# Sums of squares: four squares added on POOL ahead of each product with ones, instead of two

**Profiler page.** One profiled execution on the slowest core, in us unless ns is written; L12 is line 12 of the kernel. 1 busy time (PEld: TensorE's weight loads), 2 busy tenths in 40 slices (PEclk: granted clock), 3 DMA queues, 4 the chain that ended last, 5 costly groups with the idle time before them and its releaser, 6 DMA issues. The chain is left out here.

```text
span 4445.8 us, 51677 instructions
## 1 busy us (share of the span) xinstructions
PE 4031.7 (91%) x20694; PEld 3142.7 (71%) x20694; DVE 2167.2 (49%) x3353; ACT 1301.5 (29%) x2259; POOL 506.4 (11%) x597
## 2 busy tenths in 40 slices
PE   7989999897999979898988799799976999998997
PEld 5878655664777769785656699677744778887875
DVE  3577655423111155676553433475565365554444
ACT  3234533222111132344333233311344211112232
POOL 1000111102212210002111111200102100000011
PEclk8999999997999989998999899899887999999999
DMA  6000000337766641000012799312001211112111
GB/s 247 33 20 1 16 1 1 139 155 314 260 249 236 210 173 39 15 1 16 1 67 107 273 337 346 106 48 86 21 1 53 76 43 48 48 48 82 50 57 57
DMA packets 73878, 453.30 MB, mean 102 GB/s; under 512 B 8000, under 2 KB 12624, under 8 KB 57680
## 3 DMA queue, kind: packets, MB, share of 16 engines
q1 hardware_dynamic: 56960, 389.73, 23.2%
q0 software_dynamic: 13088, 47.19, 3.9%
q10 hardware_dynamic: 3632, 13.63, 0.8%
HBM read 394.95 MB, written 55.57 MB: 101 GB/s over the span
## 5 line engine op out<-in xcount | busy, mean ns | idle before, releaser
L2290 PEld LDWEIGHTS psum<-words,words 128*128 128x128 f32 x4096 | 514.6, 192 | 10.4 <-issue 9.1
L2290 PE MATMUL psum<-words,words 128*128 128x160 f32 (+1 forms) x4096 | 515.9, 289 | 1.4 <-DVE words L392 0.9
L675 PE MATMUL psum<-words,words 128*128 128x512 f32 x1104 | 440.6, 399 | 32.3 <-DVE words L715 27.9
L676 PE MATMUL psum<-words,words 128*128 128x512 f32 x1104 | 441.6, 400 | 0.0
L677 PE MATMUL psum<-words,words 128*128 128x512 f32 x1104 | 436.8, 396 | 0.0
L1605 PE MATMUL psum<-words,words 128*128 128x428 f32 (+1 forms) x720 | 253.2, 352 | 29.4 <-DVE words L1698 29.4
L675 PEld LDWEIGHTS psum<-words,words 128*128 128x128 f32 x1104 | 210.9, 191 | 86.3 <-DVE words L715 29.4
L1317 PE MATMUL psum<-words 128*128 128x512 f32 (+1 forms) x504 | 255.1, 588 | 0.0
L1606 PE MATMUL psum<-words,words 128*128 128x428 f32 (+1 forms) x720 | 249.9, 347 | 0.0
L1607 PE MATMUL psum<-words,words 128*128 128x428 f32 (+1 forms) x720 | 249.1, 346 | 0.0
L677 PEld LDWEIGHTS psum<-words,words 128*128 128x128 f32 x1104 | 209.8, 190 | 48.4
(11 more groups left out here) (436 smaller groups left out, 7986.8 us busy)
## 6 DMA issues: line engine op xcount, KB each, us to landing
words<-in_w_gate SPq DMA_DIRECT2D x32, 2048.0 KB, 8.0
words<-in_w_up SPq DMA_DIRECT2D x32, 2048.0 KB, 12.5
words<-in_w_down SPq DMA_DIRECT2D x32, 2048.0 KB, 12.9
words<-in_ada_w SPq DMA_DIRECT2D x24, 2048.0 KB, 14.6
words<-in_w_in SPq DMA_DIRECT2D x55, 512.0 KB, 3.4
words<-in_w_up SPq DMA_DIRECT2D x44, 512.0 KB, 3.4
words<-in_w_down SPq DMA_DIRECT2D x44, 256.0 KB, 2.6
words<-in_x SPq DMA_DIRECT2D x2, 5120.0 KB, 22.5
```

The source lines that it names most:

```text
L675: pe.matmul(out, hi[:, j, w], S.parts[0](kt, t0, nt), start=(kt == 0), stop=False)
L676: pe.matmul(out, hi[:, j, w], S.parts[1](kt, t0, nt), start=False, stop=False)
L2290: mm = pe.matmul(k.bank[m % 2][:, u * W:(u + 1) * W], ring[:, side[j], w0:w0 + P], xgT[:, j, kt, 0:W], start=(kt == 0), stop=(kt == KD - 1))
```

**Starting point.**

- time, median of 3 runs: 4456.78 us (4451.52 to 4461.4)
- the profiled execution's span: 4445.8 us
- TensorE matmul busy: 4031.7 us (91%)
- VectorE busy: 2167.2 us (49%)
- ScalarE busy: 1301.5 us (29%)
- POOL busy: 506.4 us (11%)
- POOL's additions of squares (L591): 56, 76.1 us
- records of the products with ones (L601): 112, two for each of 56 products

**Reference program.**

```python
def rmsnorm(x, g):
    xf = x.astype(jnp.float32)
    y = xf * lax.rsqrt(jnp.mean(xf * xf, axis=-1, keepdims=True) + NORM_EPS)
    return (y * g.astype(jnp.float32)).astype(x.dtype)
...
    hl = rmsnorm(xl, norm1_g) * (1 + sc1) + sh1
    ... = split_columns(hl @ w_in)          # first block, two layers
...
    u = rms_norm(h, norm_mix[i])            # second block
    z = u @ w_in[i]
    ...
    h = h + conv_ffn(rms_norm(h, norm_ffn[i]), w_up[i], ...)
    gate = jax.nn.sigmoid(rms_norm(h, norm_ple[i]) @ w_ple_gate[i])
```

**Change tried.** POOL adds four squares into one slot, by three additions of which the last waits for the two before, and TensorE multiplies only every fourth slot with the ones. The counts of the waits on the products follow.

```diff
@@ squares (ScalarE)
-                if s >= self.RING and s % 2 == 0:
-                    act.wait_ge(self.summed, (s - self.RING) // 2 + 1)
+                if s >= self.RING and s % 4 == 0:
+                    act.wait_ge(self.summed, (s - self.RING) // 4 + 1)
...
     def pool(self, pool):
         for c, (t0, n) in enumerate(self.chunks):
-            for s in range(KD * self.sums_of * c, KD * self.sums_of * (c + 1), 2):
+            for s in range(KD * self.sums_of * c, KD * self.sums_of * (c + 1), 4):
+                a, b, d, e = (self.sq[:, (s + x) % self.RING, 0:n] for x in range(4))
                 pool.wait_ge(self.squared, s + 2)
-                a, b = self.sq[:, s % self.RING, 0:n], self.sq[:, s % self.RING + 1, 0:n]
-                pool.tensor_tensor(a, a, b, ALU.add).then_inc(self.paired, 1)
+                pool.tensor_tensor(a, a, b, ALU.add).then_inc(self.halved, 1)
+                pool.wait_ge(self.squared, s + 4)
+                pool.tensor_tensor(d, d, e, ALU.add).then_inc(self.halved, 1)
+                pool.wait_ge(self.halved, s // 2 + 2)
+                pool.tensor_tensor(a, a, d, ALU.add).then_inc(self.paired, 1)
 
     def sums(self, pe, c):
...
-            for p in range(KD // 2):
-                s = KD // 2 * (self.sums_of * c + w) + p
+            for p in range(KD // 4):
+                s = KD // 4 * (self.sums_of * c + w) + p
                 pe.wait_ge(self.paired, s + 1)
                 pe.matmul(self.k.bank[self.banks[self.sums_of * c + w]][:, 0:n], self.k.ones[:, :],
-                          self.sq[:, 2 * s % self.RING, 0:n], start=(p == 0), stop=(p == KD // 2 - 1)).then_inc(self.summed, 1)
+                          self.sq[:, 4 * s % self.RING, 0:n], start=(p == 0), stop=(p == KD // 4 - 1)).then_inc(self.summed, 1)
 
     def means(self, dve, c):
         t0, n = self.chunks[c]
-        dve.wait_ge(self.summed, KD // 2 * self.sums_of * (c + 1))
+        dve.wait_ge(self.summed, KD // 4 * self.sums_of * (c + 1))
...
@@ the second block's projection: when the positions are loaded
-            sp.wait_ge(S.summed, 16)
+            sp.wait_ge(S.summed, 8)
```

More of the change, by code:

```diff
@@ L561, in __init__ @@
         self.sums_of, self.linked = 2 if first else 1, None
-        self.hi_set, self.lo_set, self.squared, self.paired, self.summed, self.meaned, self.rooted, self.r_set, self.own = [sem() for _ in range(9)]
+        self.hi_set, self.lo_set, self.squared, self.paired, self.summed, self.meaned, self.rooted, self.r_set, self.own, self.halved = [sem() for _ in range(10)]
     def his(self, act, c, kts):
```

**After the run.** Change in run time: +0.6%.

The changed kernel takes 4481.91 us (median of 4 runs, 4478.71 to 4486.82) against 4454.15 us of the kernel before on the same chip (median of 4, 4450.4 to 4461.4). The ratio is 1.006, with a 95% interval of 1.0045 to 1.0074: by this ratio 26.7 us slower, between 20 and 33 us. The profiled execution's span is 4477.5 us.

A forecast was written before the change was run, and what follows sets the result against it. TensorE was taken to bound the kernel where the change acts, held by products behind POOL's additions. Terms 6.5 + 7 + 5.5 + 1 = 20 us slower, plus 2 us for the clock, gave 4479 us (4467 to 4491).

The forecast's parts named there:

- TensorE's order: In each of five stages, TensorE can't pass on to the next weight tile before the last product with ones.
- layer 0's projection: First layer's projection: POOL ends near 87.0 us, TensorE goes on near 87.6, 6.5 us late.
- The 0.8 us for the dependences: Layer 0's projection: 0.8 us for the extra dependences, beside 6.4 us for six more additions.
- Layer 1's projection: Same code and twelve sums, where TensorE already waits for POOL: 7 us slower.
- The second block's projection: TensorE is paced by POOL there; four more additions per half and the wait behind them: 5.5 us slower.
- The hidden part: Second block's projection: some of four more additions per half are hidden, leaving 2.5 to 3 us per half.
- the wait of 4.43 us: Second block's projection: the wait behind the additions hangs on the same sums and moves along.
- Feed-forward projection and last stage: In both stages gain and loss cancel within 1 us; 1 us enters the sum.
- The lower clock: Lower clock after TensorE's longer gaps: not in the 20 us sum, 2 us added as a guess.
- The products taken away: 28 of 56 products go in the five stages, about 0.86 us each: at most 22 us.
- The price of one addition: POOL's undisturbed addition costs 1.23 us, a short one about 0.73 us.
- The strongest way to the other side: POOL's sums come early enough to hide, half of the products' 45 us falls away: 4437 us; faster had chance 0.06.

**Why the prediction was right, and where a term was off.**

The kernel is slower by 26.7 us (20 to 33) because POOL's third addition of every four squares stands ahead of a product that TensorE can't pass: with the third addition left out and all else of the change kept, the kernel took 4454.3 us against 4452.5 before (ratio 1.0006, 0.9995 to 1.0016). In the changed kernel's trace TensorE's products stand idle for 34.0 us behind third additions; before the change they stood idle for 1.0 us in all. The kernel before with 28 additions on a scratch tile, and nothing else of the change, was already slower: 4467.3 us, ratio 1.0039 (1.0027 to 1.0052).

The forecast was 4479 us within 4467 to 4491, and 4481.9 was measured. Step by step:

- That TensorE's order bounds the stages and POOL paces the sums: so it was. In layer 0's projection POOL's last sum moved from 79.78 to 86.70 us (forecast 87.0), and the next weight tile from 81.11 to 87.84 (forecast 87.6). The 0.8 us for the dependences was right as well: at 512 columns the third addition starts 1.35 us after the second, where others start after 1.22, and at 256 columns 0.80 instead of 0.70, which makes 0.7 us for six.
- Layer 1's projection: forecast 7 us, measured 7.5 at the next tile.
- The second block's projection was mis-sized: forecast 5.5 us, with some of the four further additions of each half hidden. It lost 7.8 us. The hidden part was right: before the change POOL paused for 2.5 and 3.2 us in the two halves until squares came, the new additions filled these pauses, and its work in the first half took 2.7 us longer, where 2.5 to 3 were forecast. Missing from the forecast were one addition of the second half that met VectorE's subtraction (2.27 us instead of 1.28 to 1.31, so 1.0 us of the 3.2 by which POOL's work took longer there), 0.5 us more in each half from POOL's last addition to the next tile (1.14 us instead of 0.62), and 0.4 us each by which the second half's additions began later behind their tile and the tile behind them took longer. That the wait of 4.43 us behind them would move along was right: it is there with 3.89 us.
- Feed-forward projection and last stage, forecast to cancel within 1 us: +0.2 and -0.1 us. The sums came out so, but not by the forecast's terms alone. In the feed-forward projection the tile behind the first sums begins 0.4 us late and the second sums are 1.7 us shorter, and the clock, which the forecast had apart, takes 1.6 us back; that it ends at +0.2 is in part luck. In the last stage the first sums cost 1.0 us and the second give 1.2.
- The lower clock, set at 2 us as a guess without a row, was under-sized: 1.2 us behind each layer's sums, 1.6 us in the tile between the sums of the feed-forward projection (13.15 us instead of 11.59, at a granted clock of 0.87 instead of 1.00) and 0.4 us behind those of the second block's projection, some 4.4 us together. The granted clock was 0.65 in layer 0's sums and 0.91 in the tile behind, 1.00 in both before. The Trainium skill, in "TensorE: Matmul & The Clock Gate", Part 1, says that the engine's clock is gated by how busy it has been; the trace agrees, 1.00 beside 0.65 with the same kind of product. With each product issued twice the clock in these tiles came back to 1.00, and the kernel was still at 4478.7 us, so the clock is the smaller part.
- The products taken away, at most 22 us: they are no 22 us on the path. Without the third additions the five stages were shorter by 4.6 us in the trace, of which slow beginnings of the tiles behind the layers' sums took 2.7 back, and the time showed no gain. Where POOL sets the pace, a product less only makes TensorE wait longer.
- The price of one addition came from the rows, 1.23 us, and held (1.22 to 1.35 from start to start) where VectorE was not in the way. The Trainium skill, in the "GPSIMD Engine Reference", section 3.1, gives about 2.6 cycles per element for an addition of two tensors, at the 1.2 GHz of its section 1; for 512 elements that is an estimate of 1.11 us, without what starting the instruction costs, and the trace's 1.22 us agrees with it.

The strongest way to the other side was that POOL's sums come early enough to hide, with a gain to 4437 us (by its own terms, half of 45 us off 4456.8, it should have read 4434). It holds for the second sums of the last two stages, which are 1.7 and 1.2 us shorter; in the first sums of both TensorE waits for POOL, 2.5 and 2.2 us.

**What to carry to other kernels.**

Before work is moved from the busiest engine to one that is 11% busy, look at the stretch in question: if the idle engine's last result and the busy engine's need of it are as close as POOL's 79.78 and TensorE's 81.11 us here, every instruction added ahead of it delays the busy engine nearly in full: POOL's last sum came 6.9 us later and TensorE's next tile 6.7. Where the idle engine pauses before its last result, as in the second block's projection, the added work fills the pause first. Compare prices on the path and not by count: two records of TensorE (one product, 0.86 us) were saved for one of POOL (1.22 to 1.35 us). And where some stages have room and others don't, the trace says it stage by stage; the mean share of busy time does not.

**What the runs showed of the hardware that was not expected.**

POOL's addition takes much longer while VectorE subtracts two tiles in SBUF. In the second block's projection of the kernel after, POOL:

```profile
2886.90 2.67 POOL L591 TENSOR_TENSOR words<-words 128x512 f32<-128x512 f32 x1 [40.87 <-ACT words L584]
2889.54 1.28 POOL L593 TENSOR_TENSOR words<-words 128x512 f32<-128x512 f32 x1
...
2914.73 1.31 POOL L591 TENSOR_TENSOR words<-words 128x512 f32<-128x512 f32 x1
2915.98 2.27 POOL L593 TENSOR_TENSOR words<-words 128x512 f32<-128x512 f32 x1
2918.32 1.27 POOL L595 TENSOR_TENSOR words<-words 128x512 f32<-128x512 f32 x1
```

and VectorE in the same stretches:

```profile
2884.55 2.74 DVE L573 SCALAR_TENSOR_TENSOR words<-words,gain,words 128x512 fp32r<-128x512 f32 x4
2887.20 1.22 DVE L719 TENSOR_TENSOR words<-words,words 128x1024 fp32r<-128x1024 f32 x1
...
2915.49 1.63 DVE L719 TENSOR_TENSOR words<-words,words 128x1024 fp32r<-128x1024 f32 x1
```

The additions that meet VectorE's work last 2.67 and 2.27 us, their neighbours 1.27 to 1.31, and VectorE's own subtraction 1.63 instead of 1.22. The Trainium skill, in the "GPSIMD Engine Reference", section 1, says that POOL shares its ways into SBUF with VectorE and that they contend when an instruction of VectorE has two inputs in SBUF; these rows agree. An addition that is already running when VectorE's subtraction begins keeps its time (1.31 us at 2914.73), and VectorE's subtraction is the longer one. The contention is in the kernel before as well (the longest of its additions lasts 2.94 us), and the first addition of every stage meets VectorE in both kernels. But in the second half of the second block's projection none of the eight additions before lasts longer than 1.30 us, and one of the twelve after 2.27, so there it is 1.0 us of the difference.

An addition whose two inputs are the same scratch tile lasts 1.03 us, one of two different tiles 1.26, both of 512 columns. Whether the shared input or the place of the tiles makes that difference was not tried.
